# First FFN's second product in six summed groups, own weights loaded during it, own products at the head of the mixer

**Profile.** The page is one execution under the profiler, slowest core; times in us unless marked ns, Lnnn a source line. Parts: engine busy times, 40 slices in busy tenths (PEclk is TensorE's granted clock), DMA queues, the critical chain, the costliest instruction groups (busy, mean ns, idle before and its releaser), DMA issues.

```text
span 591.1 us, 6756 instructions; the slowest of 8 cores (586.7 to 591.1 us)
## 1 busy us (share of the span) xinstructions
PE 564.0 (95%) x2765; PEld 423.8 (72%) x2765; DVE 247.3 (42%) x351; ACT 188.7 (32%) x292; POOL 82.4 (14%) x56
## 2 busy tenths in 40 slices
PE   6999999999999999999999999899999999999666
PEld 5888888888888888888888889797756566533211
DVE  3755443344334334422756422894870354200001
ACT  4763233233223323322222223465440255110010
POOL 0022121121121121100000000476330200000000
PEclk7999999999999999999999999889999999999998
DMA  8835233323322332333242332793899989999995
GB/s 173 284 91 160 82 98 106 102 78 106 106 85 94 108 101 79 105 107 106 72 133 82 117 100 69 185 338 128 277 308 287 339 304 305 340 317 307 303 337 195
DMA packets 22783, 103.69 MB, mean 175 GB/s; under 512 B 2656, under 2 KB 3040, under 8 KB 16992
## 3 DMA queue, kind: packets, MB, share of 16 engines
q1 hardware_dynamic: 22752, 103.25, 55.3%
HBM read 102.98 MB, written 0.26 MB: 175 GB/s over the span
## 4 chain that ended last, share of the span: by engine, by line
PE 82%; DVE 8%; DMA 7%; ACT 2%; issue 1%; SPq 0%; DVEq 0%; ACTq 0%
PE psum L263 23%; PE psum L265 22%; PE psum L264 22%; DMA wring<-w_own 6%; PE psum L912 5%; PE psum L684 3%; PE psum L839 2%; DVE xl L455 1%; DVE hres L1228 1%; DMA hres<-x_t 1%; DVE av L1274 1%; DVE fo L1222 1%; PE psum L414 1%; PE psum L930 1%; PE psum L821 1%
## 5 line engine op out<-in xcount | busy, mean ns | idle before, releaser
L263 PE MATMUL psum<-xh,whi 128*128 128x512 f32 (+1 forms) x416 | 161.1, 387 | 5.8 <-DVE xl L455 5.7
L264 PE MATMUL psum<-xl,whi 128*128 128x512 f32 (+1 forms) x416 | 158.9, 382 | 0.0
L265 PE MATMUL psum<-xh,wlo 128*128 128x512 f32 (+1 forms) x416 | 158.9, 382 | 0.0
L322 ACT ACTIVATE whi<-raw 128x1024 fp32r<-128x1024 f32 x77 | 81.4, 1059 | 201.2 <-PE psum L265 201.1
L328 DVE TENSOR_TENSOR wlo<-raw,whi 128x1024 fp32r<-128x1024 f32 x67 | 81.9, 1225 | 53.5 <-ACT whi L322 53.1
L263 PEld LDWEIGHTS psum<-xh,whi 128*128 128x128 f32 x416 | 80.1, 193 | 21.6 <-DVE xl L455 6.6
L265 PEld LDWEIGHTS psum<-xh,wlo 128*128 128x128 f32 x416 | 80.0, 192 | 14.8
L264 PEld LDWEIGHTS psum<-xl,whi 128*128 128x128 f32 x416 | 80.1, 192 | 14.5 <-issue 0.2
L263 PE MATMUL psum<-ah,whi 128*128 128x512 f32 (+1 forms) x198 | 73.2, 370 | 0.0
L265 PE MATMUL psum<-ah,wlo 128*128 128x512 f32 (+1 forms) x198 | 72.6, 367 | 0.0
L264 PE MATMUL psum<-al,whi 128*128 128x512 f32 (+1 forms) x198 | 72.0, 364 | 0.0
(11 more groups left out here) (212 smaller groups left out, 490.2 us busy)
## 6 DMA issues: line engine op xcount, KB each, us to landing
wring<-w_own SPq DMA_DIRECT2D x45, 1024.0 KB, 15.9
raw<-w_ffn SPq DMA_DIRECT2D x66, 512.0 KB, 4.1
wring<-w_own SPq DMA_DIRECT2D x8, 768.0 KB, 18.7
raw<-w_kv SPq DMA_DIRECT2D x11, 512.0 KB, 4.2
wring<-w_own SPq DMA_DIRECT2D x4, 640.0 KB, 8.3
hres<-x_t SPq DMA_DIRECT2D x8, 256.0 KB, 8.6
wring<-w_own SPq DMA_DIRECT2D x3, 512.0 KB, 28.9
raw<-w_ffn SPq DMA_DIRECT2D x4, 256.0 KB, 6.3
```

The lines of the kernel that those rows point to most:

```text
L263: e.matmul(dst, lhs_hi, rhs_hi, start=start, stop=False, skip_group_check=True)
L264: e.matmul(dst, lhs_hi, rhs_lo, start=False, stop=False, skip_group_check=True)
L265: return e.matmul(dst, lhs_lo, rhs_hi, start=False, stop=stop, skip_group_check=True)
L322: e.activation(whi[n0 % RING][:], raw[n0 % RING][:], ACT.Copy).then_inc(S["hi_ready"], 1)
```

**Timings so far.**

| what | before |
| --- | --- |
| time, median of three | 595.43 us (595.38 to 596.6) |
| profiled execution, its span | 591.1 us (core 5, the slowest) |
| PE busy | 564.0 us, 95% |
| DVE, ACT, POOL busy | 247.3, 188.7, 82.4 us |
| DMA moved | 103.69 MB, mean 175 GB/s |
| loads of own weights | 60, first issued at 371.5 us, last at 555.9 us |

**Task.**

```python
f = _swiglu(_rmsnorm(h, ffn1_pre_w), ffn1_w1, ffn1_w2)      # 1024 -> 2 x 2816 -> 1024
h = h + 0.5 * _rmsnorm(f, ffn1_post_w)
m = _token_mixer(_rmsnorm(h, mix_pre_w), ...)               # w_in, w_uq, w_ukv, two branches, w_out
h = h + _rmsnorm(m, mix_post_w)
f = _swiglu(_rmsnorm(h, ffn2_pre_w), ffn2_w1, ffn2_w2)
h = h + 0.5 * _rmsnorm(f, ffn2_post_w)
```

**Patch.** The second product of the first FFN is made in six groups of inner tiles (4, 4, 4, 4, 2, 4), each as soon as its tiles are there; DVE adds each group's eight output tiles into `fo`. So `ah` and `al` hold six tiles in place of 22. Low parts are written over the raw unit, so the ring takes two arrays in place of three. The last group goes by halves of tokens. The first eight units of own weights are loaded during the first FFN into the memory that `ah` and `al` leave; nine more are issued behind the first four key units, as the first own products free places. The own products `cqrq`, `rg`, `gm` now stand ahead of the keys, the keys are made at full width, `gr` stands behind the scores. POOL sums the squares of three half norms in place of two, ahead of its splits of key weights. `uq` no longer has places of its own, and the places of the later units are taken in another order.

```diff
+W2_CHUNKS = [4, 4, 4, 4, 2, 4]
+A_SLOTS = 6
...
-SLOT_ORDER = [12, 6, 7, 0, 1, 9, 11, 2, 3, 4, 5, 8, 10, 13, 14]
+FIRST_TURNS = [*range(EARLY_SLOTS), 0, 1, 2, 3, 4, 5, 6, 7, 0]
+SLOT_ORDER = [12, 1, 2, 9, 11, 8, 10, 13, 14, 3, 4, 5, 6, 7, 0]
...
     def load(e, src, n0):
         if n0 >= RING:
-            e.wait_ge(S["lo_ready"], n0 - RING + 1)
+            e.wait_ge(S["unit_used"], n0 - RING + 1)
...
             def own(n):
...
-                elif slot < EARLY_SLOTS:
-                    sp.wait_ge(S["unit_used"], UM - 2 + (slot >= 2) + (slot >= 3))
-                elif slot in INPUT_SLOTS:
-                    sp.wait_ge(S["unit_used"], UNIT_OF["rv1"] + 1)
                 elif slot in KEY_SLOTS:
                     made(sp, "s3")
                 elif slot == LATENT_SLOT:
                     sp.wait_ge(S["cnl_ready"], NKV)
+                    sp.wait_ge(S["rk_ready"], 2)
                     sp.wait_ge(S["rqT_ready"], 2)
                 elif slot in RING_SLOTS[::2]:
                     made(sp, "v3")
...
+            for n in range(RING, UM):
+                load(sp, wf1[n], n)
+                if n % 5 == 0 and n // 5 <= EARLY_SLOTS:
+                    own(n // 5 - 1)
+            for n in range(UM, UM + RING):
+                load(sp, wkv[n - UM], n)
+            for n in range(EARLY_SLOTS, len(FIRST_TURNS)):
+                own(n)
             for n in range(UM + RING, U_END):
...
+            def ffn_out(c, m, half=0):
+                n = W2_CHUNKS[c]
+                t = HALVES[half] if c == LAST else slice(0, T)
+                for i in range(n):
...
+                    mm = s3(pe, hi, lo, ah[:, j % A_SLOTS, t], al[:, j % A_SLOTS, t],
+                            psum[:, f_bank(c, m, half), t], i == 0, i == n - 1)
...
-            first_units(1, UM, (0, 1, 2))
...
+            own_product("cqrq", of_own, (CQ0, CQ0), itertools.islice(units, 4))
+            sum_columns(pe, POST1 + 1)
+            own_product("cqrq", of_own, (CQ0, CQ0), units)
+            broadcast(pe, POST1 + 1)
...
+            own_product("rg", of_own, (2 * RDV, 2 * RDV))
...
+            sum_columns(pe, PREM)
...
+            project("ckv0", enters=True)
+            project("ckv1", range(2))
+            sum_columns(pe, PREM + 1)
...
+            own_product("gr", of_own, (HALF, HALF))
             was_read(pe, "yT")
             own_product("br", lambda k: yT[:, k % 2, k // 2, :], (HALF, HALF))
...
-            split_lo(pool, UM + 1)
-            split_lo(pool, UM + 2)
-            for k in range(2 * KD):
-                accumulate(pool, PREM + k // KD, k % KD)
...
+            for m in range(KD):
+                accumulate(pool, POST1 + 1, m)
+            for k in range(KD):
+                accumulate(pool, PREM, k)
+            split_lo(pool, UNIT_OF["ckv0"])
+            split_lo(pool, UNIT_OF["ckv1"])
+            for k in range(KD):
+                accumulate(pool, PREM + 1, k)
```

More of the change, by code:

```diff
@@ L1 @@
+import itertools
 import math
@@ L41 @@
 UNIT = KD * P
-W1_UNITS, W2_UNITS = 2 * NJ, len(PART) * KD
 RING = 4
+AHEAD = 3
+W2_CHUNKS = [4, 4, 4, 4, 2, 4]
+LAST = len(W2_CHUNKS) - 1
+CHUNK_J0 = [sum(W2_CHUNKS[:c]) for c in range(LAST + 1)]
+CHUNK_OF = [c for c, n in enumerate(W2_CHUNKS) for _ in range(n)]
+A_SLOTS = 6
+STEPS = []
+for _c, _n in enumerate(W2_CHUNKS):
+    for _i in range(_n):
+        STEPS.append(("w1", CHUNK_J0[_c] + _i))
+        if _c and _i == (_n - 1 if _c == LAST else 0):
+            STEPS.append(("w2", _c - 1))
+STEPS.append(("w2", LAST))
+UNIT0, UM = {}, 0
+for _kind, _i in STEPS:
+    UNIT0[_kind, _i] = UM
+    UM += 2 if _kind == "w1" else W2_CHUNKS[_i]
 HALVES = [slice(0, T // 2), slice(T // 2, T)]
 KV_UNITS = ["ckv0", "ckv1", "kr", "rk0", "rk1", "rv0", "rv1", "rv2", "rv3", "kn", "v"]
-UF1 = 0
-UM = UF1 + W1_UNITS + W2_UNITS
 U_END = UM + len(KV_UNITS)
@@ L123, with f_index, f_bank, f_halves @@
         RELEASE.append(("own_used", _count))
+def f_index(c, m, half=0):
+    return KD * c + KD * half + m
+def f_bank(c, m, half=0):
+    return (0, 1, 2, 4)[m % 4] if c == LAST else 4 + m % 4
+def f_halves(c):
+    return range(2) if c == LAST else range(1)
+F_DONE, _count = {}, 0
+for _kind, _c in STEPS:
+    if _kind == "w2":
+        for _half in f_halves(_c):
+            for _m in range(KD):
+                _tiles = (_m + 1) * W2_CHUNKS[_c]
+                if _tiles % KD == 0 and _half == f_halves(_c)[-1]:
+                    F_DONE[_c, _m, _half] = ("unit_used", UNIT0["w2", _c] + _tiles // KD)
+                else:
+                    _count += 1
+                    F_DONE[_c, _m, _half] = ("f_made", _count)
 def pi_parts(n):
@@ L221, in build @@
     post2_row = at("post2_row", [P, HALF], F32, dg_at)
[L222 to L233, removed]
+    tm = at("tm", [P, HALF], F32, fo_at)
+    tr = at("tr", [P, HALF], F32, fo_at + 2048)
+    yc = at("yc", [P, 2, RDV], F32, fo_at + 4096)
+    yg = at("yg", [P, 2, RDV], F32, fo_at + 5120)
+    yT = at("yT", [P, 2, 2, OWN], F32, fo_at + 6144)
+    oT = at("oT", [P, HP, OWN], F32, fo_at + 7168)
+    mg = at("mg", [P, HALF], F32, fo_at + 8192)
+    mT = at("mT", [P, HP, 2, OWN], F32, fo_at + 10240)
+    st = at("st", [P, RH, TB, OWN], F32, fo_at + 12288)
+    rq_pair = at("rq_pair", [P, 2, 2, OWN], F32, fo_at + 16384)
+    act2 = at("act2", [P, FF // 2], F32, fo_at)
+    silu2 = at("silu2", [P, 2, 512], F32, fo_at + 5632)
     aT = at("aT", [P, NJ // 2, P], F32, xh_at + 16384)
@@ L257, in build @@
             "yg_ready merged m_square h2_ready h2_square h2_factor f_square fin_ready").split()
-    sems += [f"bank{b}_read" for b in range(8)] + [f"own{i}" for i in range(SLOTS + len(INPUT_SLOTS))]
+    sems += [f"bank{b}_read" for b in range(8)] + [f"own{i}" for i in range(SLOTS)]
+    sems += [f"{n}{i}" for n in ("squared", "summed") for i in range(NORMS)]
     S = {n: nc.alloc_semaphore(n) for n in sems}
@@ L332, in tile, with split_hi_ahead, split_lo_ahead @@
         return whi[n0 % RING][:, P * k:P * k + P], wlo[n0 % RING][:, P * k:P * k + P]
+    def split_hi_ahead(e, u):
+        if u + AHEAD >= RING:
+            split_hi(e, u + AHEAD)
+    def split_lo_ahead(e, u):
+        if u + AHEAD >= RING:
+            split_lo(e, u + AHEAD)
     def blocks_of(n):
-        return (0, 1) if n in FIRST_HALF else (2, 3) if n - 1 in FIRST_HALF else range(TB)
+        return range(TB) if n not in BY_HALVES else (0, 1) if n in (POST1, PREM) else (2, 3)
     def tokens_of(n):
@@ L339, in tokens_of, with square_slot @@
         return slice(P * blocks_of(n)[0], P * (blocks_of(n)[-1] + 1))
-    BY_HALVES = (PREM, PREM + 1)
+    def square_slot(n, i):
+        first = POST1 if n < PREM else PREM
+        return (KD * (n - first) + i) % 4 if n in BY_HALVES else i % 2
     def square_at(n, i):
-        return (sq + av)[i % 4] if n in BY_HALVES else sq[(SQ0[n] + i) % 2]
-    def square(e, n, i, src, cols=slice(0, T)):
+        slot = square_slot(n, i)
+        if n not in BY_HALVES:
+            return sq[slot][:]
+        return (sq if n < PREM else av)[slot // 2][:, HALVES[slot % 2]]
@@ L347, in square @@
+    def square(e, n, i, src):
         slots = 4 if n in BY_HALVES else 2
         if i >= slots:
[L349 to L354, removed]
-    def accumulate(e, n, i):
[L357 to L362, removed]
+            e.wait_ge(S[f"summed{n}"], i - slots + 1)
+        elif n in (POST1 + 1, PREM + 1):
+            e.wait_ge(S[f"summed{n - 1}"], KD - slots + i + 1)
+        elif n == CKV:
+            e.wait_ge(S["col_ready"], n)
+        e.activation(square_at(n, i), src, ACT.Square).then_inc(S[f"squared{n}"], 1)
@@ L456, in enter_dve, with f_done, f_added @@
                                in1=xh[:, k, t].bitcast(F32), op0=ALU.mult, op1=ALU.subtract).then_inc(S["xl_ready"], 1)
[L458 to L463, removed]
+    def f_done(e, c, m, half=0):
+        sem, value = F_DONE[c, m, half]
+        e.wait_ge(S[sem], value)
+    def f_added(e, c, m, half=0):
+        e.wait_ge(S["f_added"], f_index(c, m, half) + 1)
     SPLIT_AT = (1, 5)
-    SUM_AT, CAST_AT = (1, 3), (4, 6)
-    LAG = 2
     WARM_START = 10
@@ L517, in own @@
                 sp.dma_start(wring[slot][:, 0:size], wown[n][:, 0:size]).then_inc(S[f"own{slot}"], 16)
-            before = {UM + RING: 4, UM + RING + 3: EARLY_SLOTS - 4}
-            early = iter(range(EARLY_SLOTS))
+            for n in range(RING, UM):
[6 more added lines that the diff above has]
+                own(n)
             for n in range(UM + RING, U_END):
-                for _ in range(before.get(n, 0)):
-                    own(next(early))
                 load(sp, wkv[n - UM], n)
-            sp.dma_start(maskb[:], mask).then_inc(S["mask_landed"], 16)
-            sp.wait_ge(S["sin_ready"], 4)
-            sp.dma_start(dec[:], decay).then_inc(S["dec_landed"], 16)
-            sp.dma_start(postm_row[:], rows[:, 0, :]).then_inc(S["postm_landed"], 16)
-            for n in range(EARLY_SLOTS, len(OWN_UNITS)):
```

(241 more changed lines are left out.)

389 lines of the change are left out of this document (126 added, 263 removed), and 6 rows, old and new, of the table PRODUCTS.

**Estimate beforehand.** The stream of own weights was taken to set the end: value product's end 470 us, stream's end 580, span 589, with 4.3 us more 593; fuller streaming could gain a few us. Predicted 591 us, range 579 to 602.

**Outcome.** The kernel now needs 1.1% more time.

The change makes the kernel slower: 601.85 and 601.89 us against 595.38 to 596.60 us of the kernel before, a ratio of 1.0109, 95% interval 1.0088 to 1.0129. The profiled execution took 601.85 us, its span is 599.7 us (core 5, the slowest, as before).

The account below looks back on a forecast made before the run.

Parts of the forecast that it names:

- the end hangs on the stream of weights: At the kernel's end: its last 37 us before 582.3 wait for own weights, so the change gains what that stream gains.
- about 35.7 MB would be left after the value product: Late stream: after five units go into places free by about 457 us, 37 units are left, 35.7 MB.
- The 110 to 112 us forecast for them: Late stream: time for the last 35.7 MB at 319 to 324 GB/s, counted from the value product's end.
- early loading leaves this stream alone: Early loads move 8 MB out of the full stretch, but the later stream again waits for places.
- the time of the value product: Mixer, before the scores: the new value product was put to end at 470 us; all hangs on this.
- the forecast 580 us: End of the stream of own weights, put at 580 us, against 582.3 us in the kernel before.
- the sum: Value product's end 470 us, stream's end 580 us, span 589 us, and 593 with 4.3 us between span and time.
- The first FFN did not keep its length: First FFN, to about 377 us: same products, added DVE sums in its idle time, so its length should stay.
- The new order at the head of the mixer: Between FFN and keys: cqrq, rg and gm, some 15 us, already done, against two key units (11 us) not done.
- the first key product follow its inputs: Before the keys: POOL's sums and splits hold the first keys to about 399 us; last inputs enter at about 405 us.
- 3 us between the value product and the scores: Mixer: value product's end at 470 us, scores at about 473 us, against 484.1 us in the kernel before.
- The slow case named in the prediction: The chain of norms over POOL, ACT and DVE takes 8 us longer, value product ends at 478 us, time 601 us.

**Why the prediction was wrong.**

I predicted 591 us, and slightly likelier faster than not; the kernel takes 601.9 us and is 1.1% slower.

**The main cause of the loss** is that the product `gr` was put behind the scores. Its weights sit in four of the fifteen places until then, and the stream of own weights, which sets the end of this kernel, has no place to go on: it runs at 191 GB/s between 448 and 482 us, where the kernel before ran at 334 (with `gr` alone put back ahead of the scores, at 262). When the scores begin, 35.7 MB are left in place of 31.4, which is 13 us at 317 GB/s; the scores come 4.5 us earlier; the stream's end is 8.9 us later. That one move, made alone in the kernel before, made it about 11 us slower (604.2 against 593.2 us on the same chip, a ratio of 1.0184); taken back alone in the changed kernel, it brought the ratio from 1.0109 down to 1.0039.

**That the end hangs on the stream of weights** was right. With half of the bytes of the last weights left out, and the same products, the changed kernel took 587.41 us.

**That about 35.7 MB would be left after the value product** (the product that makes the values, the last before the scores) was right: 35.7 MB are left at the scores, 0.3 us later. The 110 to 112 us forecast for them was nearly right: it took 112.9 us, from 478.3 to 591.2. So was the statement that early loading leaves this stream alone. With the eight early units loaded behind the FFN's last weights instead, the kernel took 601.7 us (median; 1.0154 of the kernel before), and the same 35.6 MB were left.

**The step that failed is the time of the value product**: 470 us forecast, 478.3 measured. The prediction counted the bytes that `gr` behind the scores leaves over, but set against them a value product that comes early: the kernel before had 35.0 MB left at 472.6 us, so that 35.7 MB from 470 us on are no loss, and from 478.3 us on they are. Of the 11.2 us by which the stream ended later than the forecast 580 us, 8.3 are this step; the other 2.9 are the stream's 112.9 us, of which the sum took 110. After the stream's end the sum had 9 us of work and 4.3 us between span and time; 8.5 and 2.2 were measured. The late value product is the sum of three misjudged terms: some 3 us, 2.5 us and 2.7 us. Lines that show its parts, the first from the kernel before, the others from the kernel after (start us, us, engine, line; the last from the chain):

```profile
375.95 0.28 PE L265 MATMUL psum<-ah,wlo 128*128 128x256 f32 x1
```

```profile
379.92 0.28 PE L301 MATMUL psum<-ah,wlo 128*128 128x256 f32 x1
...
395.44 0.58 PE L426 MATMUL psum<-cst,acc 128*128 128x1 f32 x4 [2.37 <-POOL acc L413]
...
406.31 0.48 PE L299 MATMUL psum<-xh,whi 128*128 128x512 f32 x1
```

```profile
478.14 0.23 PE psum L301
```

- The first FFN did not keep its length: its last matmul started at 375.9 us before and 379.9 us after. The trace places 3.1 us of this: a wait of 2.0 us that ends at 37.9 us, for the low part of an FFN unit, and 0.8 and 0.3 us at the last group. Before, the fifth unit's load was issued at 13.6 us, when a raw unit was split; now low parts lie over the raw units, and it is issued at 22.4 us, after the first unit was used. That the 2.0 us come from these later loads fits the order, but no run tried it.
- The new order at the head of the mixer brought less than I counted. From the FFN's end to the scores the kernel before took 107 us, and 100 without the 7.0 us of `gr`; the changed one takes 98.5, where I had counted 96. I let the first key product follow its inputs from 399 us on. It begins at 406.3 us, because the rows of `gm` ahead of it stand behind a wait for the second norm, whose sums POOL ends at 395.3 us. With the sum that stands right before the keys moved behind most of the first one, it still began at 405.4 us. The five sums of the last group that stand on the chain before that (1.7 us) were to fall into DVE's idle time.
- I put 3 us between the value product and the scores; there are 0.3.

The slow case named in the prediction, a value product at 478 us and a time of 601 us, came out in its numbers, but in part by chance. It rested on a chain of norms 8 us longer; between the FFN's end and the first key product there were some 4 us more than the forecast had (26.2 in place of 22), and the longer FFN and the missing 2.7 us before the scores, which that case did not name, count as well.

What else the slower kernel holds is small: with `gr` back ahead of the scores it is 1.0039 of the kernel before, its scores 3.4 us later and its stream's end 2.9 us later. The longer FFN is of that size; that it is the cause was not tried by itself.

**What to carry to other kernels.**

Where a stream of loads sets the end, judge a reordering by when each buffer comes free, not by when its data are needed: a product moved back off the critical chain keeps its weights' buffers, and the loads behind it wait. Count the bytes that are left at a fixed point near the end (here the scores): that count was 31.4 MB in both kernels with the product ahead and 35.6 to 35.7 MB in those with it behind, whatever had been loaded long before, and with the time of that point and the rate (302 to 325 GB/s) it tells kernels apart. Loading eight units up to some 330 us earlier, into stretches with room, took nothing off it, because the last loads waited for the same places.

**What the runs showed of the hardware.**

A copy of 128x2 elements on DVE took 2.31 us, where a copy of the same size 17 us later took 0.16 us. In the timeline of the kernel after (start us, us, engine, line) it ends as POOL's second split of key weights ends, at 400.1 us: the split of 2.52 us had begun at 397.56, the copy 0.25 us later.

```profile
397.56 2.52 POOL L358 TENSOR_TENSOR wlo<-raw,whi 128x1024 fp32r<-128x1024 f32 x1
```

```profile
397.81 2.31 DVE L1330 COPY rscol<-rcol 128x2 f32<-128x2 f32 x1
```

This fits what the Trainium skill says on the page "SBUF — State Buffer", section "Who interferes with whom": a DVE copy that uses the port pair shared with GpSimd is blocked for the whole of a GpSimd instruction that came first. The copy stands on the chain of the norms, and is about 2 us longer there; what the time would gain without it was not tried.

With all eight cores streaming, a core at a DMA share of 0.97 to 1.00 moved 289 to 334 GB/s in the stretches shown. The Trainium skill's "HBM Reference", section "Specifications (TRN2)", gives about 358 GB/s per core where both cores of a pair stream; the trace stays 7 to 19% below that.
